# The width-3 convolution of a feed-forward stage in 32x32 instead of 64x64 TensorE tiles

**Trace summary.** The page is one execution under the profiler, slowest core; times in us unless marked ns, Lnnn a source line. Parts: engine busy times, 40 slices in busy tenths (PEclk is TensorE's granted clock), DMA queues, the critical chain, the costliest instruction groups (busy, mean ns, idle before and its releaser), DMA issues.

```text
span 1480.2 us, 28522 instructions; the slowest of 8 cores (1470.1 to 1480.2 us)
## 1 busy us (share of the span) xinstructions
PE 1378.0 (93%) x9196; PEld 698.6 (47%) x9196; DVE 899.7 (61%) x1419; ACT 662.6 (45%) x1163; POOL 328.4 (22%) x833
## 2 busy tenths in 40 slices
PE   2599999999998999999998999998999899999994
PEld 1245556575553455555544444555544344444441
DVE  2287888877677253353347887888766724543345
ACT  3446677567004323323336666766710442223323
POOL 3132231123210222222222322213121122222220
PEclk9899999999999999999999999999999999999997
DMA  9777574559995353453454665443486335553453
GB/s 170 144 81 118 80 108 73 77 87 175 165 216 100 48 72 41 62 75 45 57 115 73 147 124 87 71 68 62 75 146 146 57 55 79 76 79 45 64 77 116
DMA packets 118126, 138.91 MB, mean 94 GB/s; under 512 B 28240, under 2 KB 69216, under 8 KB 117984
## 3 DMA queue, kind: packets, MB, share of 16 engines
q0 software_dynamic: 73664, 99.84, 47.4%
q1 hardware_dynamic: 44320, 37.24, 9.4%
HBM read 213.93 MB, written 12.32 MB: 153 GB/s over the span
## 4 chain that ended last, share of the span: by engine, by line
PE 85%; DVE 5%; DMA 3%; issue 3%; ACT 2%; POOL 1%; SPq 0%; DVEq 0%; ACTq 0%; POOLq 0%
PE psb L372 37%; PE psb L611 23%; PE psb L425 5%; PE psb L585 5%; PE psb L542 4%; PE psb L633 4%; PE psb L532 3%; DVE GT L889 2%; DMA X<-xT 2%; PE psb L476 1%; PE psb L397 1%; DMA WB<-w_in 1%; POOL ST L1239 1%; ACT FT L855 1%; DVE GV L1141 1%
## 5 line engine op out<-in xcount | busy, mean ns | idle before, releaser
L611 PE MATMUL psb<-H,WB 128*128 128x512 bf16 (+1 forms) x1920 | 366.8, 351 | 7.0 <-DVE H L898 4.8
L372 PE MATMUL psb<-H,WB 128*128 128x512 bf16 (+1 forms) x1896 | 356.5, 347 | 2.3 <-DVE US L1005 2.2
L841 ACT ACTIVATE UPB<-psb 128x512 bf16<-128x512 f32 (+1 forms) x240 | 123.3, 532 | 390.4 <-PE psb L611 368.5
L611 PEld LDWEIGHTS psb<-H,WB 128*128 128x128 bf16 x1920 | 173.5, 99 | 197.3 <-issue 21.6
L372 PEld LDWEIGHTS psb<-H,WB 128*128 128x128 bf16 x1896 | 170.3, 98 | 180.6 <-issue 3.3
L929 DVE SCALAR_TENSOR_TENSOR X<-psb,MOD,X 128x512 f32<-128x512 f32 x224 | 164.9, 749 | 102.6 <-PE psb L372 60.6
L1141 DVE SCALAR_TENSOR_TENSOR GV<-psb,PV,FT 128x512 bf16<-128x512 f32 (+1 forms) x120 | 71.8, 664 | 255.2 <-ACT FT L855 255.2
L372 PE MATMUL psb<-GV,WB 128*128 128x512 bf16 (+1 forms) x800 | 148.7, 347 | 0.0
L1198 POOL DMA_DIRECT2D WB<-w_in x104 | 55.4, 534 | 269.6 <-PE psb L372 102.6
L372 PEld LDWEIGHTS psb<-GV,WB 128*128 128x128 bf16 x800 | 71.8, 98 | 75.5
L663 ACT ACTIVATE SQ<-X 128x512 bf16<-128x512 f32 (+1 forms) x104 | 52.1, 547 | 114.4 <-DVE X L929 65.6
(11 more groups left out here) (140 smaller groups left out, 1663.0 us busy)
## 6 DMA issues: line engine op xcount, KB each, us to landing
WB<-w_in POOLq DMA_DIRECT2D x104, 256.0 KB, 5.5
WB<-w_up POOLq DMA_DIRECT2D x96, 256.0 KB, 4.9
X<-xT SPq DMA_DIRECT2D x48, 256.0 KB, 5.9
WB<-w_ada POOLq DMA_DIRECT2D x48, 256.0 KB, 7.4
WB<-w_dn POOLq DMA_DIRECT2D x96, 128.0 KB, 2.9
yT<-X SPq DMA_DIRECT2D x32, 256.0 KB, 2.6
WB<-w_ro POOLq DMA_DIRECT2D x32, 160.0 KB, 4.7
UP<-US SPq DMA_DIRECT2D x64, 64.0 KB, 4.2
```

The lines of the kernel that those rows point to most:

```text
L372: ins = e.matmul(PSB[b][:, 0:ct.cn], lhsT=wt[:, k, :], rhs=rhs(k, ct), start=(k == 0), stop=(k == kc - 1))
L611: ins = e.matmul(PSB[b][:, 0:ct.cn], lhsT=wt[:, k, :], rhs=hr(k, ct), start=(k == 0), stop=(k == 7))
L841: e.activation(out=ct.halo_w(UPB, ub + GF * half + k2, 2), in_=ps(ct, "up", p, c, ct.idx), func=AF.Copy).then_inc(*up_a.up("up", p, c, ct. ...
```

**Timings so far.**

| | before |
| --- | --- |
| time, median of 3 (us) | 1474.71 (1474.69 to 1475.79) |
| the profiled execution's own time (us) | 1481.78 |
| its span in the trace (us) | 1480.2 |
| granted TensorE clock, mean of the slowest core | 0.979 |
| TensorE busy, share of the span | 93% |
| VectorE, ScalarE, GpSimd busy | 61%, 45%, 22% |
| TensorE's share of the chain that ended last | 85% |
| of it the convolution's matmuls, line 633 | 4% |

**Computes.**

```
# x_prompt (8, 2048, 1024), x_sample (128, 8, 1024); D_FF = 3072
h = rmsnorm(x) * (1 + scale2) + shift2
up = h @ w_up                                   # (B, T, 2 * D_FF)
full = concat([ffn_buf, up], axis=1)            # two earlier rows in front
out = full[:, 0:t] * w[0]
for j in range(1, 3):
    out = out + full[:, j:j + t] * w[j]
up = out + b                                    # causal depthwise convolution, width 3
g, v = split(up, 2, axis=-1)
x = x + gate2 * ((gelu(g) * v) @ w_down)
```

**Change tried.** The convolution takes all four chunks of a group at a time. The array runs as sixteen 32x32 tiles: row group r reads channels 32r to 32r+31, column group k belongs to chunk k, and bank r of four collects row group r of the four chunks. For one column tile the gate half (4 banks, 48 matmuls) and the value half (4 banks, 48 matmuls) are issued one after the other. One completion signal per half replaces one per chunk. The order of work is that of a new `ffn_plan`: the convolution of group q-1 is spread by column tiles between the up projections of group q, and the down projection of group q-1 follows the last of them; the down projection of the last but one group is split around the convolution of the last. The diagonals are built per group instead of per pair, the squares of the next pass's norm are placed between up projections, and the host permutes by quarters instead of halves.

```diff
-    DG3 = alloc("DG3", [128, 2, 12, 64], BF16)
+    DG3 = alloc("DG3", [128, 2, 24, 32], BF16)
...
+        def ffn_plan(p):
+
+            nt = 3 if p == 0 else 2
+            for q in range(NG):
+                for i in range(GF):
+                    for half in (0, 1):
+                        ahead = p < NPASS - 1 and q == NG - 1 and i in (1, 2)
+                        lo = 4 * (i - 1) + 2 * half
+                        if ahead:
+                            yield "squares", q, lo, lo + 2
+                        yield "proj", q, i, half
+                        if ahead:
+                            yield "ahead", q, lo, lo + 2
+                    if q > 0 and i < nt:
+                        yield "taps", q - 1, 0, i
+                    if q > 0 and i == nt - 1:
+                        for f in range(4 if q == NG - 1 else 8):
+                            yield "down", q - 1, f, 0
+            yield "taps", NG - 1, 0, 0
+            for f in range(4, 8):
+                yield "down", NG - 2, f, 0
+                if f % 2 and f // 2 - 1 < nt:
+                    yield "taps", NG - 1, 0, f // 2 - 1
+            yield "last", NG - 1, 0, 0
...
-                                for tap in range(3):
-                                    for r in range(2):
-                                        for j in range(2):
-                                            src = ct.halo_r(UPB, ub + GF * half + i - 1 + j, 2, tap)[64 * r:64 * r + 64]
-                                            ins = e.matmul(PSB[pb[r]][64 * j:64 * j + 64, 0:ct.cn], lhsT=DG3[64 * r:64 * r + 64, dk, 6 * half + 3 * j + tap, :], rhs=src, start=(tap == 0), stop=(tap == 2))
-                                        if tap == 2:
-                                            ins.then_inc(*mm.up(name, p, q, i - 1 + r, ct.idx))
...
+                    elif what == "taps":
+                        ct, ub = tiles[j], (q % 2) * 2 * GF
+                        for half, name, freed in ((0, "cg", ffg_a), (1, "cv", gv_v)):
+                            w.wait_ge(*dg3_v.at(p, half, q))
+                            pb = []
+                            for k in range(GF):
+                                pb.append(bank(freed, p, q, k, ct.idx))
+                                counts.bank[(name, p, q, k, ct.idx)] = pb[-1]
+                                w.wait_ge(*upc_p.at("halo", p, 24 * half + q * GF + k))
+                                w.wait_ge(*up_a.at("up", p, 24 * half + q * GF + k, ct.idx))
+                            for tap in range(3):
+                                for k in range(4):
+                                    for r in range(4):
+                                        src = ct.halo_r(UPB, ub + GF * half + k, 2, tap)[32 * r:32 * r + 32]
+                                        ins = e.matmul(PSB[pb[r]][32 * k:32 * k + 32, 0:ct.cn], lhsT=DG3[32 * r:32 * r + 32, q % 2, 12 * half + 3 * k + tap, :], rhs=src, start=(tap == 0), stop=(tap == 2))
+                            ins.then_inc(*mm.up(name, p, q, ct.idx))
...
+                        for k in range(GF):
+                            if j > 0:
+                                w.wait_ge(*gv_v.at(p, q, k, tiles[j - 1].idx))
+                            elif q > 0:
+                                w.wait_ge(*gv_v.at(p, q - 1, k, tiles[-1].idx))
+                            w.wait_ge(*mm.at("cg", p, q, ct.idx))
+                            e.activation(out=ct.tmp(FT[k]), in_=ps(ct, "cg", p, q, k, ct.idx), func=AF.Gelu_apprx_tanh, bias=pv("bfd", q * GF + k), scale=1.0).then_inc(*ffg_a.up(p, q, k, ct.idx))
```

More of the change, by code:

```diff
@@ L161, in build @@
     HB = alloc("HB", [128, 20], F32)
-    IDN = alloc("IDN", [128, 224], BF16)
-    ID64, MASK, OB = IDN[:, 0:64], IDN[:, 64:96], IDN[:, 96:224]
+    IDN = alloc("IDN", [128, 192], BF16)
+    ID32, MASK, OB = IDN[:, 0:32], IDN[:, 32:64], IDN[:, 64:192]
     ONES = alloc("ONES", [128, 128], BF16)
@@ L320, in mix_plan, with up_chunks @@
                         yield what, k
-        def up_chunks(q, i, tiles):
-            if (q, i) == (0, 1):
+        def up_chunks(q, i, half, tiles):
+            if (q, i, half) == (0, 0, 0):
+                return [(h, k, ct) for ct in tiles for k in (0, 1) for h in (0, 1)]
+            if q == 0 and i < 2:
                 return []
-            if (q, i) == (0, 0):
-                return [(half, k, ct) for ct in tiles for k in (0, 1) for half in (0, 1)]
-            return [(half, i, ct) for half in (0, 1) for ct in tiles]
+            return [(half, i, ct) for ct in tiles]
         def ring_free(w, ring, n, size):
@@ L597, in pe_program @@
                 sweep("wo", (p,), [("w_out", f) for f in range(8)], 8, lambda k, ct: ct.flat2(YA, k), ya_ready, tiles, x_v, "n2", p)
-                for what, q, i in pairs_plan():
+                for what, q, i, j in ffn_plan(p):
                     if what == "proj":
                         got = {}
-                        for half, k2, ct in up_chunks(q, i, tiles):
+                        for half, k2, ct in up_chunks(q, i, j, tiles):
                             c = 24 * half + q * GF + k2
@@ L613, in pe_program @@
                             mm.also("slab", m)
[L614 to L618, removed]
-                            bq = rms_open("n1", p + 1, tiles[0])
[L620 to L628, removed]
-                                for tap in range(3):
-                                    for r in range(2):
-                                        for j in range(2):
-                                            src = ct.halo_r(UPB, ub + GF * half + i - 1 + j, 2, tap)[64 * r:64 * r + 64]
-                                            ins = e.matmul(PSB[pb[r]][64 * j:64 * j + 64, 0:ct.cn], lhsT=DG3[64 * r:64 * r + 64, dk, 6 * half + 3 * j + tap, :], rhs=src, start=(tap == 0), stop=(tap == 2))
-                                        if tap == 2:
-                                            ins.then_inc(*mm.up(name, p, q, i - 1 + r, ct.idx))
[L636 to L639, removed]
@@ new lines, in pe_program @@
+                    elif what == "taps":
[14 more added lines that the diff above has]
+                            ins.then_inc(*mm.up(name, p, q, ct.idx))
+                    elif what == "ahead":
+                        if i == 0:
+                            bq = rms_open("n1", p + 1, tiles[0])
+                        for ch in range(i, j):
+                            rms_ch(bq, tiles[0], ch)
+                        if j == 8:
@@ L640, in pe_program @@
                             rms_close(bq, "n1", p + 1, tiles[0])
-                    else:
+                    elif what != "squares":
                         gb = (q % 2) * GF
@@ L645, in gv_ready @@
                             w.wait_ge(*gv_v.at(p, q, k, ct.idx))
-                        if q == NG - 1:
+                        if what == "last":
                             sweep("dn", (p, q), [("w_dn", q, f) for f in range(8)], GF, lambda k, ct: ct.flat2(GV, gb + k), gv_ready, tiles, x_v, "nf", p, p == NPASS - 1)
-                            continue
-                        for f in range(8):
-                            proj("dn", (p, q, f), ("w_dn", q, f), GF, lambda k, ct: ct.flat2(GV, gb + k), gv_ready, tiles, x_v)
+                        else:
+                            proj("dn", (p, q, i), ("w_dn", q, i), GF, lambda k, ct: ct.flat2(GV, gb + k), gv_ready, tiles, x_v)
         def act_program(e):
@@ L830, in act_program @@
                     w.wait_ge(*csn_out.at())
-                ft = 0
-                for what, q, i in pairs_plan():
+                for what, q, i, j in ffn_plan(p):
                     ub = (q % 2) * 2 * GF
                     if what == "proj":
-                        for half, k2, ct in up_chunks(q, i, tiles):
+                        for half, k2, ct in up_chunks(q, i, j, tiles):
                             c = 24 * half + q * GF + k2
@@ L838, in act_program @@
                             if q >= 2:
-                                w.wait_ge(*mm.at("cv" if half else "cg", p, q - 2, k2 | 1, tiles[-1].idx))
+                                w.wait_ge(*mm.at("cv" if half else "cg", p, q - 2, tiles[-1].idx))
                                 w.wait_ge(*upc_p.at("out", p, c - 2 * GF))
                             e.activation(out=ct.halo_w(UPB, ub + GF * half + k2, 2), in_=ps(ct, "up", p, c, ct.idx), func=AF.Copy).then_inc(*up_a.up("up", p, c, ct.idx))
[L842 to L859, removed]
@@ new lines, in act_program @@
+                    elif what == "taps":
+                        ct = tiles[j]
+                        for k in range(GF):
[5 more added lines that the diff above has]
+                            e.activation(out=ct.tmp(FT[k]), in_=ps(ct, "cg", p, q, k, ct.idx), func=AF.Gelu_apprx_tanh, bias=pv("bfd", q * GF + k), scale=1.0).then_inc(*ffg_a.up(p, q, k, ct.idx))
+                    elif what == "squares":
+                        squares("n1", p + 1, tiles[0], i, j)
```

(76 more changed lines are left out.)

**After the run.** The edit cost 0.56% of the run time.

The changed kernel took 1482.93 us (median of 21 executions) beside 1475.81 us of the kernel before (21 executions); the ratio is 1.0056, 95% interval 1.003 to 1.0081. It is slower by half a per cent.

What follows compares the result with a forecast made beforehand. TensorE was taken to bound the feed-forward stage, its convolution holding it 76 us. 25 us saved by denser bursts less 6 us of new waits gave net 19 us: 1455 us, range 1441 to 1478.

Steps and rivals of the forecast that it cites:

- denser bursts: Feed-forward convolution, both passes: sixteen tiles side by side instead of four shorten TensorE's hold, 25 us saved over six groups each.
- 6 us given back in waits: Second pass: down projection directly after the last burst waits for gelus and products, 1.2 us on each of five groups.
- sixteen tiles overlap better than four: Feed-forward convolution: matmuls start every 16 ns sustained, 1.54 us per burst of 96.
- The prediction's way to the other side: Convolution: starts 29 ns apart, burst 2.8 us, sample tile adds about 12 us, ends near 1493 us; chance of slower 0.21.
- whatever its width: Convolution: a burst takes 1.54 us at any width, as the sample tile's 96 small matmuls are bound by starts too.
- the down projection behind a burst waits for gelu and product: Second pass: second down tile needs four gelus and four products, one down tile covers 0.85 us; 1.2 us a group.
- all six groups of the first pass save alike: First-pass convolution: 5.1 us per four chunks against 7.2, counted for each of six groups.
- the rest of the kernel stays as it is: Outside the feed-forward stage: no term in the forecast, whose savings and waits all lie in that stage.

**Why the prediction was wrong.**

The prediction was 1455 us, faster by 19 us: 25 us saved by denser bursts, 6 us given back in waits. Measured was a kernel 0.56% slower, 1482.93 us. Of the saving the bursts gave 13.0 us, the down projection took 12.9 us back, and the loss came from outside the stage.

**That sixteen tiles overlap better than four, right, but sized 4 us too large.** The prediction's way to the other side, that sixteen tiles overlap no better and matmuls start 29 ns apart, did not come: a burst, the 96 matmuls of the convolution of one column tile, took 1.88 us with 512 columns, 19.5 ns each, against an estimate of 16 ns plus the change of tile size. With 128 columns it held TensorE 1.40 us, so it isn't the same "whatever its width", as the forecast had it. A steady group's convolution fell from 7.2 to 5.3 us in the first pass (5.1 forecast) and from 5.4 to 3.9 us in the second (3.4 forecast). Six groups a pass would make 11.4 + 9.4 = about 21 us, not 25. Starts every 12.5 ns were read from twelve matmuls of 128 columns; ninety-six of 512 columns did not come near that.

**That the down projection behind a burst waits for gelu and product, right in kind, too small in size.** Forecast were 1.2 us a group, 6 us; the down projection of the second pass grew by 8.2 us (69.1 to 77.3), about 1.6 us a group, as much as the bursts of a group save. It is the new order of work that brings this wait: in the kernel before, an up projection of 6.9 us stood between convolution and down projection. The larger tiles in the new order were not run. With the down projection moved one up projection later this pass's stage fell from 297.2 to 289.0 us, and the kernel with that and with the copies named below on ScalarE took 1468.5 and 1470.0 us. The Trainium skill warns of this in "TensorEngine Tiling (Array Packing)", section "PSUM Bottleneck": tiling makes TensorE faster but not the emptying of PSUM, which may become the bottleneck after a fourfold speed-up. The trace agrees for the stretch right behind a burst, though the bursts are only 1.45 times as fast as before (2.72 to 1.88 us): four down matmuls came 0.66 us apart, the time of one product on VectorE; with an up projection between, the wait is gone.

**That all six groups of the first pass save alike, wrong: the step that cost the gain.** The prediction counted 2.1 us for each. A burst wants all eight PSUM banks, and in the last group of that pass the norm of the next pass holds one, and VectorE still reads others. TensorE waited 0.96, 2.0 and 1.5 us there for ScalarE, whose table loads of 1.28 us now lay on the path, then 1.7 and 2.05 us for VectorE, and after the waits for ScalarE the granted clock was at 0.58 of full for 7 us: the 48 down matmuls there took 11.1 instead of 7.8 us. So the whole stage took 345.5 us in this pass, as before (345.6). With the norm moved ahead of these bursts, and the copies named below on ScalarE, it took 339.3 us, against 344.7 with the copies alone moved.

**That the rest of the kernel stays as it is, which the forecast took without a word, wrong: this made the loss.** Savings and waits cancel: convolution 13.0 us less, down projection 12.9 us more. The main cause of the measured half per cent is one copy of 32 elements a partition on GpSimd, in a stage that the change doesn't touch. It normally ends within 1.31 us; on one core of eight it took 9.69 us, while VectorE's multiplies followed each other without a break, and TensorE waited 4.8 us, after which its granted clock stood at 0.54 for 7 us. The kernel before has the same accident, but seemingly in fewer executions, and the forecast has no term for it. The time is that of the slowest of eight cores. With these copies on ScalarE the changed kernel took 1476.9 us instead of 1481.7, and the kernel before, which has the same copy, 1474.9 instead of 1476.7. The gap between the kernels, 6.5 us in the first comparison, is 2.0 us with the copies moved in both. Of the 2.0 us, 0.7 lie in the second pass's feed-forward stage (296.6 to 297.3); the rest was not taken apart.

**What stays open.** In the kernel before the time or the late end of a core points to a starved copy in 4 of 19, 6 of 19 and 3 of 9 executions, in the changed kernel in 16 of 16. These counts are near ones, as with the copies on ScalarE a core still ended at 1478.1 us once; seen in the traces are one starved copy in the kernel before and two in the changed one. There the copy starts 688 to 708 ns into a multiply in both kernels. The two starved ones of the changed kernel started earliest of all, at 688 ns, but that of the kernel before, at 699 ns, lies among those that weren't starved. What shifts the odds isn't shown. That it is VectorE that starves the copy rests on the end times, not on a run without the multiplies.

**What to carry to other kernels.**

Denser matmuls paid here only where what reads their banks was ready: put work that is independent between a burst and its first consumer, and count the banks that others hold before a burst takes all eight. Look at all cores before a time is explained: the slowest of eight may be slow by an accident that has nothing to do with the change, and its trace alone, or beside another such core, won't show it. A small operation on GpSimd that a chain of engines waits for was a risk here beside an unbroken row of VectorE operations.

**What the runs showed of the hardware.**

Two things were not expected. First, a GpSimd copy of 32 elements a partition can stand still for 9.69 us, until 0.14 us after the last of a row of VectorE multiplies, instead of slipping in at the next boundary between two of them, as the same copy does on the other cores (2.08 us for two copies on core 4). The Trainium skill has a ground for it in "SBUF — State Buffer", section "Who interferes with whom": a VectorE operation with two inputs in SBUF contends with a GpSimd operation that reads SBUF, and the port pair they share is an exclusive lock. The traces fit that, as the copy ended only when the row of multiplies had; no run took the multiplies away.

Second, waits of 2.0 and 1.5 us were followed by 7 us with the granted clock at 0.58, for the most part at 1.2 GHz, and the 48 matmuls there took 3.3 us more: on that core the price of the waits was nearly their length again.
